# Weighting two w_ada blocks on ScalarE and GpSimd instead of TensorE, in a fused two-block model kernel

### What does this kernel compute?

```python
c_act = jax.nn.silu(c)
mod = c_act @ w_ada + b_ada                     # (1, 1024) @ (1024, 6144)
shift_m, scale_m, gate_m, shift_f, scale_f, gate_f = jnp.split(mod, 6, axis=-1)
h = modulate(rms_norm(x, g_norm_mix), shift_m, scale_m)
u_f, v, b_g, c_g, g_logits = split(h @ w_in)    # 512, 1024, 1024, 1024, 2048 columns
gate_a, gate_b = sigmoid(g_logits + b_gate) halves
y_a = fourier_mix(u_f) @ w_fourier
y_b = (b_g * centred_conv3(c_g * v, w_conv)) @ w_conv_out
x = x + gate_m * ((gate_a * y_a + gate_b * y_b) @ w_o)
h2 = modulate(rms_norm(x, g_norm_moe), shift_f, scale_f)
x = x + gate_f * expert_choice_moe(h2)          # 16 experts, about 400 MB of weights
# then the second block: attention, gating, output
```

### What was edited?

The slots of the second and third w_ada blocks are no longer multiplied on TensorE. ScalarE multiplies each slot in place by its column of c, one unit ahead of the place where TensorE used it; GpSimd adds slot k-1 into slot k; the eighth slot then holds the block's sum over k, and TensorE sums its 128 partitions with a matrix of ones, once a block, before units 8 and 16. A slot's reload also waits for the add that read it (or the sum), and its count is given with the next big unit's first half. In units c0 and c1 ScalarE makes the first tap of the convolution, which VectorE made.

```diff
+        def sum_moved_on(eng, s):
+            if s in ada_slot:
+                b, k = ada_slot[s]
+                if k == KD - 1:
+                    eng.wait_ge(ada_summed, b)
+                else:
+                    eng.wait_ge(ada_added, ada_adds_before[b, k + 1])
...
                 if s >= HEAD_RING:
                     sp.wait_ge(slot_used, s - HEAD_RING + 1)
+                    sum_moved_on(sp, s - HEAD_RING)
...
+            for b, k in ada_steps:
+                if k:
+                    w, before = (ring[:, place(first_slot[f"ada{b}_{n}"]), :] for n in (k, k - 1))
+                    pool.wait_ge(ada_weighted, ada_weights_before[b, k])
+                    if k > 1:
+                        pool.wait_ge(ada_added, ada_adds_before[b, k - 1])
+                    nc.gpsimd.tensor_tensor(w, w, before, ALU.add).then_inc(ada_added, 1)
+
             await_bank(pool, "head", head_u["ya1"], 1)
...
-                    last.then_inc(slot_used, 1)
+                    last.then_inc(slot_used, 1 if j else 1 + others)
...
+            def sum_partitions(b, to):
+                pe.wait_ge(ada_added, ada_adds_before[b, KD - 1])
+                for g in range(4):
+                    last = mm(psum[32 * g:32 * g + 32, to, :], ones[:, 0:32], slot_in(first_slot[f"ada{b}_{KD - 1}"], g=4, n=512)[:, g, :],
+                              start=True, stop=True, tile_position=(0, 32 * g))
+                last.then_inc(ada_summed, 1)
...
-                for bk in ADA_BEFORE.get(u, ()):
-                    if bk == (1, 0):
-                        pe.wait_ge(mod_ready, 1)
-                    modulation(*bk, 3 + bk[0])
+                for b, k in ADA_BEFORE.get(u, ()):
+                    if k == KD - 1:
+                        if b == 1:
+                            pe.wait_ge(mod_ready, 1)
+                        sum_partitions(b, 3 + b)
...
+            def weigh_ada(b, k):
+                s = first_slot[f"ada{b}_{k}"]
+                arrived(act, s)
+                w = ring[:, place(s), :]
+                f(w, w, ACT.Copy, scale=c_act[:, k:k + 1]).then_inc(ada_weighted, 1)
...
                 split_ahead(head_ahead[u])
+                for b_k in ADA_BEFORE.get(u + 1, ()):
+                    weigh_ada(*b_k)
...
+                elif name in ("c0", "c1"):
+                    await_read(act, free, u)
+                    act.wait_ge(st_ready, 2 * int(name[1]))
+                    for c in range(4):
+                        w = C_CONV + 4 * int(name[1]) + c
+                        ins = f(conv[:, c, :], cv[:, c, 0:SEQ], ACT.Copy, scale=col[:, w:w + 1])
+                    ins.then_inc(conv_begun, 1)
...
+                    dve.wait_ge(conv_begun, int(name[1]) + 1)
-                    for tap in range(3):
+                    for tap in (1, 2):
```

More of the change, by code:

```diff
@@ L273, in build @@
         gate_row_done, gate_row_ready = sem("gate_row_done"), sem("gate_row_ready")
+        ada_weighted, ada_added, ada_summed = sem("ada_slots_weighted"), sem("ada_slots_added"), sem("ada_partitions_summed")
+        conv_begun = sem("conv_first_tap")
         squared, mean_ready, root_ready, scale_ready, xr_ready = (sem(n) for n in ("squared", "mean_ready", "root_ready", "scale_ready", "xr_ready"))
@@ L445, in gate_bank, with ada_before @@
             return (4 + c if c < 2 else c - 2) + 2 * tt
+        ada_steps = [bk for u in sorted(ADA_BEFORE) for bk in ADA_BEFORE[u]]
+        ada_weights_before = {bk: n + 1 for n, bk in enumerate(ada_steps)}
+        ada_adds_before = {(b, k): (KD - 1) * (b - 1) + k for b, k in ada_steps}
+        ada_slot = {first_slot[f"ada{b}_{k}"]: (b, k) for b, k in ada_steps}
+        def ada_before(u):
+            since = max((v for v in range(u) if HEAD_UNITS[v][1]), default=-1)
+            return sum(len(ADA_BEFORE.get(v, ())) for v in range(since + 1, u + 1))
+        def sum_moved_on(eng, s):
[5 more added lines that the diff above has]
+                    eng.wait_ge(ada_added, ada_adds_before[b, k + 1])
         head_u = {name: u for u, (name, _) in enumerate(HEAD_UNITS)}
@@ L498, in _ @@
                 sp.wait_ge(slot_used, HEAD_SLOTS - HEAD_RING + 2 * d + 2)
+                for s in range(HEAD_SLOTS - HEAD_RING + 2 * d, HEAD_SLOTS - HEAD_RING + 2 * d + 2):
+                    sum_moved_on(sp, s)
                 load_first(d)
@@ L618, in split_slot, with transposed_product @@
                 return [shaped(ring_r[p][:], **dims) for p in (part_place[s], place(s))]
-            def transposed_product(s, u, act_parts):
+            def transposed_product(s, u, act_parts, others=0):
                 for j in range(2):
@@ L667, in turn_norm, with modulation @@
                     last.then_inc(norm_turned, 1)
-            def modulation(b, k, to):
-                s = first_slot[f"ada{b}_{k}"]
+            def sum_partitions(b, to):
[4 more added lines that the diff above has]
+                last.then_inc(ada_summed, 1)
+            def modulation(k, to):
+                s = first_slot[f"ada0_{k}"]
                 arrived(pe, s)
@@ L701, in _ @@
                     nc.tensor.transpose(psum[:, 6, 0:5 + KD], vec2[0:5 + KD, :], ident[0:5 + KD, 0:5 + KD]).then_inc(gain_turned, 1)
-                modulation(0, k, 4)
+                modulation(k, 4)
             turn_modulation(0, 5)
             for u, (name, slots) in enumerate(HEAD_UNITS):
-                for bk in ADA_BEFORE.get(u, ()):
-                    if bk == (1, 0):
-                        pe.wait_ge(mod_ready, 1)
-                    modulation(*bk, 3 + bk[0])
+                for b, k in ADA_BEFORE.get(u, ()):
[3 more added lines that the diff above has]
+                        sum_partitions(b, 3 + b)
                 if name == "fourier_in":
@@ L719, in _ @@
                 if name in IN_CHUNK:
-                    transposed_product(first_slot[name], u, (ht_hi, ht_lo))
+                    transposed_product(first_slot[name], u, (ht_hi, ht_lo), ada_before(u))
                 elif name in ("seq01", "seq23"):
@@ L748, in _ @@
                                                      (fm_hi[:, k, :], fm_lo[:, k, :]), k == 0, k == FG - 1)
-                        end_first(last) if j == 0 else end_second(last, slots)
+                        end_first(last) if j == 0 else end_second(last, slots + ada_before(u))
                 else:
                     pe.wait_ge(st_ready, 4)
-                    transposed_product(first_slot[name], u, (st_hi, st_lo))
+                    transposed_product(first_slot[name], u, (st_hi, st_lo), ada_before(u))
                     if name == "yb0":
@@ L1130, in _ @@
             roots(0)
+            def weigh_ada(b, k):
[3 more added lines that the diff above has]
+                f(w, w, ACT.Copy, scale=c_act[:, k:k + 1]).then_inc(ada_weighted, 1)
             def modulation_rows(b, from_bank):
-                act.wait_ge(slot_used, first_slot[f"ada{b}_{KD - 1}"] + 1)
+                if b:
+                    act.wait_ge(ada_summed, b)
+                else:
+                    act.wait_ge(slot_used, first_slot[f"ada0_{KD - 1}"] + 1)
                 f(mod_rows[b], bank(from_bank), ACT.Copy).then_inc(mod_rows_ready, 1)
@@ L1534, in _ @@
                     await_read(dve, free, u)
-                    for tap in range(3):
+                    dve.wait_ge(conv_begun, int(name[1]) + 1)
+                    for tap in (1, 2):
                         for c in range(4):
                             w = C_CONV + tap * KD + 4 * int(name[1]) + c
[L1538 to L1542, removed]
+                            ins = V.scalar_tensor_tensor(conv[:, c, :], cv[:, c, tap:tap + SEQ], col[:, w:w + 1], conv[:, c, :],
+                                                         ALU.mult, ALU.add)
                         link(ins)
```

### What did one profiled run look like?

The page is one execution under the profiler, slowest core; times in us unless marked ns, Lnnn a source line. Parts: engine busy times, 40 slices in busy tenths (PEclk is TensorE's granted clock), DMA queues, the critical chain, the costliest instruction groups (busy, mean ns, idle before and its releaser), DMA issues.

```text
span 1362.3 us, 15741 instructions
## 1 busy us (share of the span) xinstructions
PE 1008.5 (74%) x6817; PEld 522.3 (38%) x6817; DVE 338.4 (25%) x490; ACT 239.4 (18%) x350; POOL 25.1 (2%) x81
## 2 busy tenths in 40 slices
PE   5999999796766666575665656666665666799998
PEld 1889989521211111111111111111111111399988
DVE  2556347510000000000000000000000000378875
ACT  2423434200000000000000000000000000366655
POOL 1000010000000000000000000000000000000000
PEclk8899999798978688887878877788788878999999
DMA  9997796799999999999999999999999999984330
GB/s 369 380 327 252 253 299 239 327 390 430 425 429 429 427 429 429 427 429 429 428 429 429 428 428 430 428 428 430 428 428 430 427 428 429 347 278 140 110 124 32
DMA packets 89609, 496.38 MB, mean 364 GB/s; under 512 B 5160, under 2 KB 57804, under 8 KB 61148
## 3 DMA queue, kind: packets, MB, share of 16 engines
q1 hardware_dynamic: 87616, 489.31, 88.6%
q0 software_dynamic: 1568, 6.24, 1.3%
q10 hardware_dynamic: 380, 0.16, 0.0%
HBM read 494.64 MB, written 1.05 MB: 364 GB/s over the span
## 4 chain that ended last, share of the span: by engine, by line
DMA 61%; PE 35%; DVE 2%; issue 1%; ACT 1%; SPq 0%; ACTq 0%
DMA ring<-in_w_up_e 21%; DMA ring<-in_w_down_e 19%; DMA ring<-in_w_gate_e 19%; PE psum L608 8%; PE psum L610 8%; PE psum L609 8%; PE psum L903 4%; PE psum L929 2%; PE psum L674 1%; DMA ring<-in_w_ada 1%; DMA ring<-in_w_in 1%; PE psum L965 1%; PE psum L729 1%; DVE ring_r L1437 0%; PE psum L666 0%
## 5 line engine op out<-in xcount | busy, mean ns | idle before, releaser
L903 PE MATMUL psum<-ring,arena 128*32 128x512 f32 x2048 | 305.6, 728 | 199.3 <-DMA ring<-in_w_up_e 116.8
L929 PE MATMUL psum<-ring,arena 128*32 128x512 f32 x992 | 171.5, 807 | 91.8 <-DMA ring<-in_w_down_e 84.3
L903 PEld LDWEIGHTS psum<-ring,arena 128*32 128x32 f32 x2048 | 61.1, 122 | 399.8 <-DMA ring<-in_w_up_e 157.0
L1437 DVE TENSOR_TENSOR ring_r<-ring,ring_r 128x2048 fp32r<-128x2048 f32 x55 | 124.6, 2288 | 65.0 <-ACT ring_r L1116 64.8
L608 PE MATMUL psum<-ring_r,ht_hi 128*128 128x256 f32 (+1 forms) x384 | 114.5, 298 | 5.5 <-DVE ht_lo L1441 5.2
L929 PEld LDWEIGHTS psum<-ring,arena 128*32 128x32 f32 x992 | 35.8, 130 | 209.8 <-DMA ring<-in_w_down_e 146.2
L1116 ACT ACTIVATE ring_r<-ring 128x2048 fp32r<-128x2048 f32 x55 | 103.9, 1910 | 57.9 <-PE psum L610 32.9
L610 PE MATMUL psum<-ring_r,ht_lo 128*128 128x256 f32 (+1 forms) x384 | 113.3, 295 | 0.0
L609 PE MATMUL psum<-ring_r,ht_hi 128*128 128x256 f32 (+1 forms) x384 | 112.9, 294 | 0.0
L608 PE MATMUL psum<-ht_hi,ring_r 128*128 128x256 f32 x384 | 108.3, 282 | 0.0
L610 PE MATMUL psum<-ht_hi,ring_r 128*128 128x256 f32 x384 | 107.2, 279 | 0.0
(11 more groups left out here) (258 smaller groups left out, 753.2 us busy)
## 6 DMA issues: line engine op xcount, KB each, us to landing
ring<-in_w_gate_e SPq DMA_DIRECT2D x64, 2048.0 KB, 36.4
ring<-in_w_up_e SPq DMA_DIRECT2D x64, 2048.0 KB, 35.8
ring<-in_w_down_e SPq DMA_DIRECT2D x58, 2048.0 KB, 35.9
ring<-in_w_in SPq DMA_DIRECT2D x38, 1024.0 KB, 10.1
ring<-in_w_ada SPq DMA_DIRECT2D x24, 1024.0 KB, 11.1
ring<-in_w_down_e SPq DMA_DIRECT2D x8, 1024.0 KB, 22.5
ring<-in_w_conv_out SPq DMA_DIRECT2D x4, 1024.0 KB, 5.5
ring<-in_w_o SPq DMA_DIRECT2D x4, 1024.0 KB, 13.1
```

Source lines behind the costliest of these rows:

```text
L903: last = mm(psum[32 * g:32 * g + 32, b, :], cur[h][:, k, :], w[:, g, :], start=(k == 0), stop=(k == KD - 1), tile_position=(0, 32 * g))
L929: last = mm(psum[32 * q:32 * q + 32, 2 + n, :], act_t[:, f % 4, (f // 4) * CAP:(f // 4 + 1) * CAP], w[:, kk, n * BANK:(n + 1) * BANK], sta ...
L1437: V.tensor_tensor(ring_r[place(s)][:], ring[:, place(s), :], ring_r[part_place[s]][:].bitcast(F32), ALU.subtract).then_inc(lo_ready, 1)
```

### What were the times without the change?

| what | before |
|---|---|
| time, median of 3 runs | 1363.65 us (1363.28 to 1365.02) |
| the profiled execution's own time | 1364.12 us |
| its span | 1362.3 us |
| TensorE matmul busy | 1008.5 us (74%) |
| VectorE busy | 338.4 us (25%) |
| ScalarE busy | 239.4 us (18%) |
| GpSimd busy | 25.1 us (2%) |
| moved from HBM | 494.64 MB, 364 GB/s over the span |
| chain that ended last | DMA 61%, PE 35%, DVE 2% |

### What happened to the run time?

The edit hardly moved the run time (-0.36%).

The change took 1358.43 us (median of 6 runs, 1357.31 to 1360.3) against 1363.34 us before (6 runs): a ratio of 0.9964, 95% interval 0.9952 to 0.9977. That is faster by 4.9 us, where 12.6 us had been forecast; the time lies above the range.

A forecast was written before the change was run, and what follows sets the result against it. TensorE was taken to set the pace from about 50 to 225 us, with DMA bounding the experts behind. 1363.65 - 13.9 (slots) + 1.0 (wait at the sums) gave about 1351 us; predicted 1351.0, range 1348.5 to 1355.5.

The forecast's parts named there:

- What TensorE gives up: From about 50 to 225 us: sixteen slots leave TensorE, two sums return, so fourteen times 0.99 us, 13.9 us, are saved.
- the experts start earlier: Behind the head: experts are bound by DMA, but their whole stage starts earlier by the same amount, 13.9 us.
- The cost of GpSimd: At the two sums before units 8 and 16: 1 us set aside for a wait, as little slack is left.
- relieved by the taps: In units c0 and c1: VectorE loses the first taps of the convolution to ScalarE; no size given.
- The length of an add: GpSimd's 2048 elements: about 2.0 us from its short copies, 4.0 us if two inputs cost double; an estimate.
- The close place: Last slot of each block: in the 11.5 us unit before the sum, the add ends at 8.7 to 10.7 us.
- The way to slower: Third block: adds of some 10 us queue, the sum comes about 17 us late, time 1367 us; chance of slower 0.04.

### Why was the prediction wrong?

**The main cause.** GpSimd's adds hold up VectorE, and VectorE, which had slack before, becomes the engine that TensorE waits for. Fourteen adds took 75.0 us; VectorE's passes over a slot, 2.29 us each before, took up to 6.7 us beside them, its busy time rose by 41.4 us, and TensorE stood idle for 8.2 us ahead of unit b0, the eighth of the head, because VectorE's copy out of a PSUM bank, on which that unit's start waits, queued behind two such passes. With the adds cut to 64 of 2048 columns, and all else as in the change, the kernel took 1347.91 us instead of 1358.43 us, and that wait was gone. The Trainium skill has the rule behind it in "SBUF — State Buffer", § Who interferes with whom: a VectorE instruction with two SBUF inputs contends with a GpSimd instruction that reads SBUF, and whichever came first keeps the shared ports for the whole instruction while the other is blocked. The trace agrees: a pass begun 0.54 us into an add of 5.08 us ended 2.14 us after that add.

The two passes were over the slots of unit b0 itself, and its first half needs only the first of them, which ended at 95.09 us, while the unit began at 102.34 us. With the copy between the two passes it might have begun some 6 us sooner (an estimate from these times); no run tried that.

**What TensorE gives up: right.** The prediction took sixteen slots off TensorE, put two sums back, and counted fourteen times 0.99 us, 13.9 us. Between the places of the two sums seven slots went, and with the short adds that stretch took 80.17 us instead of 87.25 us before: 1.01 us a slot, 14.2 us for fourteen. The whole kernel was then 15.8 us faster than before (ratio 0.9885, interval 0.9867 to 0.9903, that is 13.2 to 18.1 us). About 1 us of the rest in the profiles, an estimate, is not the slots': at the start of the head, behind a wait of TensorE for VectorE of about 2 us, the granted clock stood at 0.50, the lower of its two levels (1.2 and 2.4 GHz), for 5.9 us before and for 3.5 us with the short adds, and this time went from 3.5 to 5.6 us among the changed kernels, whose TensorE work there is the same. That the experts start earlier by what the head gains held too: in the change the head ended 5.9 us earlier and the experts began 5.9 us earlier (265.09 against 270.97 us).

**The cost of GpSimd: the step that failed.** The prediction set 1 us aside, for a wait at the two sums. It counted only the time of GpSimd's own adds, as something that either fits into a unit or makes the sum late, and took VectorE to be relieved by the taps. No term stood for VectorE. The missing term is 8.2 us of idle TensorE, and what came with it: after the idle stretch the granted clock was 0.55 from 102 to 106 us, near its lower level, so that matmuls came every 0.21 us instead of 0.12 us from 102.3 to 105.7 us. At a spacing of 0.12 us that stretch of 3.3 us would have been about 1.9 us, some 1.4 us less. With the wait of 0.7 us at the second sum this makes 10.3 us, beside the measured 10.5 us between the long and the short adds.

**The length of an add: too low.** From GpSimd's short copies the prediction estimated 2.0 to 4.0 us; the adds took 4.6 to 6.5 us, 5.36 us on average, since they wait for VectorE in turn. The Trainium skill's "GPSIMD Engine Reference", § 3.1, has 4497 ns for an add of 2048 float32 elements; the shortest here are near it. At the lower estimate the missing term would have been small, as far as a copy stands for an add of that length: with copies in place of the adds, 2.4 us each on average, TensorE waited for nothing but the start of the head, and the kernel took 1349.23 us (one run), inside the predicted range. The close place, the last slot of a block, was found right all the same: the sum of the third block waited 0.7 us, against 1 us set aside for both.

**The way to slower.** The prediction's way to a slower kernel was adds of 10 us that queue up in the third block and make its sum 17 us late. This did not occur. The loss came with the second w_ada block, early in the head, where units without weights of their own follow each other quickly and VectorE also has the convolution.

**What was ruled out.** With the first tap back on VectorE, the kernel took 1356.79 us (ratio 0.9946, interval 0.9929 to 0.9963), 1.6 us under the change by the medians, so the first tap on ScalarE does not account for the 10.5 us. With short adds and slots held longer, so that the queue of loads waited 74.1 us for GpSimd (84.2 us in the change), it took 1348.92 us.

### What carries over to other kernels?

Work moved to GpSimd is not free for VectorE, even where no data passes between them: before moving it, add the time of GpSimd's SBUF operations to VectorE's load wherever VectorE runs operations with two operands in SBUF, and ask whether the stage that TensorE waits for still has that much slack. Here 75.0 us of adds cost VectorE 41.4 us. VectorE had been busy for only 11.5 of the 25 us in which the loss came, and it became the bottleneck when it was held up for some 4 us at a time. A short GpSimd operation was absorbed (fourteen copies of 2.4 us cost TensorE no wait), a long one at the wrong place was not.

### What did the runs show of the hardware?

While GpSimd added, VectorE's two-operand passes over SBUF made almost no progress, rather than running at a reduced rate: three passes, begun 0.54 to 1.21 us into an add, each ended 2.14 us after it, where a pass alone takes 2.29 us. The blocked time shows as busy time of VectorE, not as a wait, so the lists of waits name only the engine behind it. Operations with an operand in PSUM kept their length beside an add: a copy of 128x512 took 0.69 us, and two subtractions with one operand in PSUM and one in SBUF 1.27 us. An operation with a single tensor from SBUF was held up too: four first taps on VectorE took 4.07 us beside an add and 1.14 us before. The other way round, GpSimd waits as well: of its two adds from 88.38 us the first took 4.57 us, and the second, begun at 93.08 us while a pass ran until 95.09 us, took 6.40 us.
